# A transformer layer on eight cores: GpSimd's long operations in quarters, and a new program order on four engines

## The edit

GpSimd's weight gain is made in four operations instead of one, and each low part of a 128x2048 tile in four subtractions instead of one; the amounts of data are the same. The programs of GpSimd, ScalarE, VectorE and TensorE, before given by loops and lists, are written out call by call in another order from the z products to the FFN's first tiles; the FFN after that keeps its order. Among the moves: on TensorE the queries come ahead of the last two turns of z, the mixers behind the first head's scores, pooled products earlier among the last heads, and one transpose of `h2` stands ahead of the last product of the output projection. On ScalarE `T_POOL`'s first high part stands ahead of the second tile's key squares, and the high part of `T_FFN + 4` ahead of the root of the FFN's norm. On GpSimd the gain stands ahead of the query heads, and the rope parts of key tiles 1 and 2 ahead of the gain. Some waits are added where the new order would otherwise leave a PSUM bank unguarded. The loads' own program is unchanged.

```diff
-            def gain_weights():
+            def gain_weights(k):
                 s = raw_slot(GAINED_ON_POOL)
-                pool.wait_ge(cols_landed, 16)
-                pool.wait_ge(raw_landed[s], raw_count(GAINED_ON_POOL))
-                w = w_raw[s][:, :].rearrange("p (k c) -> p k c", k=KT // 2)
-                pool.tensor_tensor(w, w, cols[:, C_ATTN + KT // 2:C_ATTN + KT, None]
-                                   .to_broadcast([P, KT // 2, POOLW]), ALU.mult).then_inc(w_gained, 1)
+                if k == 0:
+                    pool.wait_ge(cols_landed, 16)
+                    pool.wait_ge(raw_landed[s], raw_count(GAINED_ON_POOL))
+                w = w_raw[s][:, POOLW * k:POOLW * (k + 1)]
+                c = C_ATTN + KT // 2 + k
+                pool.tensor_tensor(w, w, cols[:, c:c + 1].to_broadcast([P, POOLW]), ALU.mult).then_inc(w_gained, 1)
...
-            def split_lo(n):
-                s, w = raw_slot(n), SIZES[n]
-                pool.wait_ge(w_hi_ready, n + 1)
-                pool.tensor_tensor(w_lo[s][:, 0:w], w_raw[s][:, 0:w], w_hi[hi_slot(n)][:, 0:w].bitcast(F32),
-                                   ALU.subtract).then_inc(w_lo_on_pool, 1)
+            def split_lo(n, part, parts=4):
+                s, w = raw_slot(n), SIZES[n] // parts
+                c = slice(w * part, w * (part + 1))
+                if part == 0:
+                    pool.wait_ge(w_hi_ready, n + 1)
+                last = pool.tensor_tensor(w_lo[s][:, c], w_raw[s][:, c], w_hi[hi_slot(n)][:, c].bitcast(F32),
+                                          ALU.subtract)
+                if part + 1 == parts:
+                    last.then_inc(w_lo_on_pool, 1)
...
             key_rope(0)
+            key_rope(1)
+            key_rope(2)
+            gain_weights(0)
+            gain_weights(1)
+            gain_weights(2)
+            gain_weights(3)
+            key_rope(3)
             query_heads()
-            key_rope(1)
-            gain_weights()
-            key_rope(2)
-            key_rope(3)
             key_rope(4)
-            split_lo(T_POOL + 1)
+            split_lo(T_POOL + 1, 0)
+            split_lo(T_POOL + 1, 1)
+            split_lo(T_POOL + 1, 2)
+            split_lo(T_POOL + 1, 3)
             key_rope(5)
             key_rope(6)
             windows(0)
             key_rope(7)
             windows(1)
+            windows(2)
+            windows(3)
             key_rope(8)
-            windows(2)
-            split_lo(T_MIX)
-            windows(3)
             pad_last_values()
-            for n in ON_POOL[2:]:
-                split_lo(n)
-            pool.wait_ge(mask_landed, 16)
+            split_lo(T_MIX, 0, 1)
+            split_lo(T_OUT, 0)
...
+            split_lo(T_OUT + 3, 2)
+            split_lo(T_OUT + 3, 3)
+            split_lo(T_FFN + 1, 0)
+            split_lo(T_FFN + 1, 1)
+            split_lo(T_FFN + 1, 2)
+            split_lo(T_FFN + 1, 3)
...
+            def square_h2(half):
+                a.wait_ge(h2_ready, half + 1)
+                if half == 1:
+                    a.wait_ge(h2_sq_done, 1)
+                a.activation(gate[:, :], h2[:, 512 * half:512 * (half + 1)], ACT.Square,
+                             accum_out=ss_h[:, half:half + 1]).then_inc(h2_sq_done, 1)
...
             split_hi(T_QB)
+            zT_high(2)
             split_hi(T_QB + 1)
             take_z(7)
             square_rows(4)
             take_z(8)
+            square_rows(6)
             zT_high(3)
-            square_rows(6)
+            take_queries(0)
+            factor_roots()
+            take_queries(1)
+            key_squares(0)
             zT_high(4)
...
-            key_squares(0)
+            query_squares()
+            key_root(0)
             values(0)
-            key_root(0)
+            split_hi(T_POOL, block=0)
             key_squares(1)
             query_roots()
-            split_hi(T_POOL, block=0)
+            split_hi(T_POOL, block=1)
+            kT_high(0)
+            key_squares(2)
             values(1)
-            key_squares(2)
-            split_hi(T_POOL, block=1)
             key_root(1)
-            kT_high(0)
             key_root(2)
             split_hi(T_POOL, block=2)
             key_squares(3)
+            split_hi(T_POOL, block=3)
+            kT_high(1)
             values(2)
-            values(3)
             key_root(3)
-            kT_high(1)
             key_squares(4)
-            split_hi(T_POOL, block=3)
             split_hi(T_POOL + 1)
...
+            square_h2(0)
+            split_hi(T_FFN + 3)
+            g_high(4)
+            g_high(5)
+            g_high(6)
+            g_high(7)
+            square_h2(1)
+            split_hi(T_FFN + 4)
+            h2_root()
+            split_hi(T_FFN + 5)
+            silu(0)
...
             def take_max(h):
                 d.wait_ge(scored, h + 1)
+                if h >= 4 and h % 2 == 0:
+                    d.wait_ge(inv_done, (h - 4) // 2 + 1)
                 c = score_at(h)
                 d.tensor_reduce(neg_max[:, h:h + 1], psf[:, c:c + KEYS], AX.X, ALU.max, negate=True)\
...
+            split_lo(T_QB)
+            split_lo(T_QB + 1)
+            z_stats(7)
+            square_rows(5)
+            z_stats(8)
+            square_rows(7)
+            factors()
+            factor_inverses()
+            zT_low(2)
+            zT_low(3)
+            key_sums(0)
+            query_eps()
+            key_norm(0)
+            query_sums()
+            split_pool_lo(0)
+            values_low(0)
+            split_pool_lo(1)
+            zT_low(4)
+            key_sums(1)
+            query_inverses()
...
+            mean_square()
+            split_lo(T_FFN + 3)
+            h2_inverse()
+            split_lo(T_FFN + 4)
+            split_lo(T_FFN + 5)
...
                 if t == 1:
                     pe.wait_ge(zT_lo_ready, 4)
-                    pe.wait_ge(zT_lo_ready, 5)
                 if t >= 3:
                     pe.wait_ge(ks_nope_ready, t - 2)
                     pe.wait_ge(w_kvb_lo_ready, 4)
                     pe.wait_ge(q_taken, 2)
+                if t == 1:
+                    pe.wait_ge(zT_lo_ready, 5)
                 if t >= 2:
                     pe.wait_ge(v_lo_ready, t - 1)
+                if t == NT:
+                    pe.wait_ge(kT_lo_ready, NT + 1)
                 if t == V_EARLY + 1:
                     pe.wait_ge(u_ready, POOL_GROUPS)
                 n = rows_of(t)
                 pe.wait_ge(ks_nope_ready, t + 1)
+                if t == 0:
+                    pe.wait_ge(q_taken, 2)
                 pe.wait_ge(ks_rope_ready, t + 1)
                 if t >= 1:
...
                 n = T_OUT + k // 2
                 wait_w(n)
+                if k == 0:
+                    pe.wait_ge(exp_done, HEADS)
                 g = k % POOL_GROUPS
                 if k < POOL_GROUPS:
                     pe.wait_ge(yp_lo_ready, POOL_GROUPS)
...
                 w_h, w_l = weight(n, slice(c, c + 512))
-                return passes(ps[:, MIXED_BANKS[half], :], y_h, y_l, w_h, w_l, k == 0, k == KT - 1)
...
+                if h == 0 and part == 0:
+                    pe.wait_ge(qT_lo_ready, 2)
+                    pe.wait_ge(mask_landed, 16)
+                    pe.wait_ge(const_r_ready, 2)
+                    pe.wait_ge(ks_nope_ready, NT + 1)
+                    pe.wait_ge(kT_lo_ready, NT + 1)
+                if h == 1 and part == 0:
+                    pe.wait_ge(v_lo_ready, NT)
+                if h >= 2 and part == 0:
+                    pe.wait_ge(exp_done, h - 1)
+                if h >= 5 and part == 0:
+                    pe.wait_ge(summed, h - 4)
+                if h >= 6 and h % 2 == 0 and part == 2:
+                    pe.wait_ge(o_ready, (h - 6) // 2 + 1)
                 c = score_at(h)
                 out = psf[:, c + keys.start:c + keys.stop]
                 q = slice(0, HD)
...
                 n = 3 * h + part
                 pe.wait_ge(probT_lo_ready, n + 1)
+                if part == 0 and h + 1 < HEADS:
+                    pe.wait_ge(exp_done, h + 2)
+                if part == 0 and h >= 2:
+                    pe.wait_ge(summed, h - 1)
                 for i in range(3):
                     t = 3 * part + i
                     last = pe.matmul(ps[:, out_bank(h), 0:2 * P],
             def spread_inverse(pair):
                 pe.wait_ge(inv_ready, pair + 1)
+                if 2 * pair + 2 < HEADS:
+                    pe.wait_ge(exp_done, 2 * pair + 3)
                 pe.matmul(ps[:, INV_BANK, INV_COLS],
                           inv_l[:, :, :].rearrange("p a c -> p (a c)"), ident[:, :],
                           start=True, stop=True).then_inc(inv_done, 1)
...
+            zq_tile()
+            z_tile(5)
+            zq_turn()
+            z_tile(6)
+            z_turn(2)
+            z_tile(7)
+            z_tile(8)
+            queries(0)
+            queries(1)
+            z_turn(3)
+            keys(0)
```

(270 more changed lines are left out.)

903 lines of the change are left out of this document (461 added, 442 removed).

## The computation

```python
z = rms_norm(h, attn_norm_g) @ w_in                      # h: 16 meta tokens, then 1024 tokens, 1024 wide
u_pool, c_q, c_kv, k_rope = jnp.split(z, [512, 896, 1152], axis=-1)
y_pool = multiscale_pool(u_pool, w_pool, pool_scale)     # causal means over 2, 4, 8, 16 rows, minus u; 4 groups
q  = rms_norm(c_q) @ w_q_b                               # 8 heads x 96
kv = rms_norm(c_kv) @ w_kv_b                             # 8 heads x (64 key + 64 value)
# per head: norms of q and k parts, rotary part, causal softmax attention -> y_mla
h = h + jnp.concatenate([y_pool, y_mla], axis=-1) @ w_out
g = rms_norm(h, ffn_norm_g)
h = h + (jax.nn.silu(g @ w_gate) * (g @ w_up)) @ w_down  # 1024 -> 2816 -> 1024
return h[:, 16:]
```

## Where the time went without the edit

| what | value |
|---|---|
| median time of 3 runs | 246.2 us |
| the profiled execution's own time | 245.33 us |
| its span, slowest core | 243.6 us (242.5 to 243.6 over the cores) |
| PE busy | 227.6 us (93%) |
| VectorE (DVE) busy | 195.9 us (80%) |
| ScalarE (ACT) busy | 169.0 us (69%) |
| GpSimd (POOL) busy | 62.2 us (26%) |
| granted TensorE clock | 1.00 in every stretch |
| HBM read | 55.18 MB, 229 GB/s over the span |

### One profiled run, no edit

The page is one execution under the profiler, slowest core; times in us unless marked ns, Lnnn a source line. Parts: engine busy times, 40 slices in busy tenths (PEclk is TensorE's granted clock), DMA queues, the critical chain, the costliest instruction groups (busy, mean ns, idle before and its releaser), DMA issues.

```text
span 243.6 us, 3559 instructions; the slowest of 8 cores (242.5 to 243.6 us)
## 1 busy us (share of the span) xinstructions
PE 227.6 (93%) x1305; PEld 195.1 (80%) x1305; DVE 195.9 (80%) x295; ACT 169.0 (69%) x235; POOL 62.2 (26%) x63
## 2 busy tenths in 40 slices
PE   6789997999989988999999999899999999999994
PEld 6679997898767886789988878688888888888982
DVE  3576995787999977878995789699969969979782
ACT  4666859956885444689996696979739568586630
POOL 1000034028977575006555771000000000000000
PEclk9999999999999999999999999999999999999999
DMA  6999999929100008289309599999999999999602
GB/s 144 268 326 335 275 335 310 301 59 303 46 0 0 4 1 225 122 253 315 125 5 320 194 262 311 331 318 331 344 340 339 331 328 340 338 343 323 253 0 86
DMA packets 10721, 55.93 MB, mean 230 GB/s; under 512 B 1440, under 2 KB 1696, under 8 KB 5456
## 3 DMA queue, kind: packets, MB, share of 16 engines
q1 hardware_dynamic: 10672, 55.67, 70.7%
q0 software_dynamic: 32, 0.03, 0.1%
HBM read 55.18 MB, written 0.52 MB: 229 GB/s over the span
## 4 chain that ended last, share of the span: by engine, by line
PE 63%; DMA 10%; DVE 10%; SPq 7%; ACT 5%; issue 3%; ACTq 0%
PE ps L1511 16%; PE ps L1513 15%; PE ps L1512 15%; DMA x_own<-in_x_own 7%; DVE w_lo L1113 3%; DMA w_raw<-in_w 3%; PE ps L1804 3%; PE ps L1814 3%; PE ps L1672 2%; PE ps L1707 2%; SPq L553 2%; DVE kT_lo L1297 2%; PE ps L1785 1%; SPq L577 1%; PE ps L1782 1%
## 5 line engine op out<-in xcount | busy, mean ns | idle before, releaser
L1113 DVE TENSOR_TENSOR w_lo<-w_raw,w_hi 128x2048 fp32r<-128x2048 f32 x32 | 73.3, 2326 | 7.9 <-ACT w_hi L761 7.9
L761 ACT ACTIVATE w_hi<-w_raw 128x2048 fp32r<-128x2048 f32 (+2 forms) x43 | 72.5, 1723 | 4.4 <-DMA w_raw<-in_w 4.4
L1511 PE MATMUL ps<-w_hi,gT_hi 128*128 128x512 f32 (+1 forms) x96 | 36.6, 381 | 1.4 <-DVE w_lo L1113 0.8
L694 POOL TENSOR_TENSOR w_lo<-w_raw,w_hi 128x2048 fp32r<-128x2048 f32 (+1 forms) x7 | 29.9, 4274 | 27.8 <-ACT w_hi L761 27.8
L1513 PE MATMUL ps<-w_hi,gT_lo 128*128 128x512 f32 (+1 forms) x96 | 35.9, 374 | 0.0
L1512 PE MATMUL ps<-w_lo,gT_hi 128*128 128x512 f32 (+1 forms) x96 | 35.8, 373 | 0.0
L1511 PEld LDWEIGHTS ps<-w_hi,gT_hi 128*128 128x128 f32 x96 | 18.1, 188 | 5.2 <-DVE w_lo L1113 1.3
L1513 PEld LDWEIGHTS ps<-w_hi,gT_lo 128*128 128x128 f32 x96 | 18.1, 188 | 3.4
L1512 PEld LDWEIGHTS ps<-w_lo,gT_hi 128*128 128x128 f32 x96 | 18.1, 189 | 3.1
L1511 PE MATMUL ps<-w_kv_hi,x_hi 128*128 128x288 f32 (+1 forms) x64 | 19.3, 302 | 0.7 <-DVE x_lo L1151 0.4
L1512 PE MATMUL ps<-w_kv_lo,x_hi 128*128 128x288 f32 (+1 forms) x64 | 18.9, 295 | 0.0
(11 more groups left out here) (217 smaller groups left out, 551.5 us busy)
## 6 DMA issues: line engine op xcount, KB each, us to landing
w_raw<-in_w SPq DMA_DIRECT2D x39, 1024.0 KB, 15.1
x_rows<-in_x_rows SPq DMA_DIRECT2D x7, 512.0 KB, 7.7
w_raw<-in_w SPq DMA_DIRECT2D x3, 768.0 KB, 14.6
w_kv_raw<-in_w_kv SPq DMA_DIRECT2D x4, 288.0 KB, 6.1
x_raw<-in_x SPq DMA_DIRECT2D x1, 1104.0 KB, 19.5
x_raw<-in_x SPq DMA_DIRECT2D x2, 512.0 KB, 10.2
x_raw<-in_x SPq DMA_DIRECT2D x1, 1024.0 KB, 13.4
x_raw<-in_x SPq DMA_DIRECT2D x2, 288.0 KB, 6.2
```

The source lines that it names most:

```text
L694: pool.tensor_tensor(w_lo[s][:, 0:w], w_raw[s][:, 0:w], w_hi[hi_slot(n)][:, 0:w].bitcast(F32), ALU.subtract).then_inc(w_lo_on_pool, 1)
L761: last = a.activation(w_hi[hi_slot(n)][:, c], w_raw[s][:, c], ACT.Copy, scale=gain)
L1113: last = d.tensor_tensor(w_lo[s][:, 0:w], w_raw[s][:, 0:w], w_h[:, 0:w].bitcast(F32), ALU.subtract)
L1511: pe.matmul(out, l_h, r_h, start=first, stop=False)
```

## Measured

About level: a run takes 0.48% less time than it did.

The new kernel takes 244.82 us (median of 14 runs, 243.89 to 247.56) beside 246.05 us for the kernel before on the same chip. The ratio is 0.9952, with a 95% interval of 0.9936 to 0.9969: 0.48% or 1.2 us faster. Forecast were 244.7 us and 1.5 us.

A forecast was written before the change was run, and what follows sets the result against it. TensorE was taken to bound the kernel wherever fed, with 6.6 us of idle time before 160 us as ceiling. Terms 1.0 + 1.2 + 0.3 - 1.0 = 1.5 us took 246.2 to 244.7 us, range 242.3 to 247.0.

The forecast's parts named there:

- The entrance: At 140 to 160 us, where TensorE lacks 1.5 us, the new order was to return about 1.0 us.
- the earlier high part: ScalarE's split of the FFN's fifth tile, no longer behind the norm's root; counted within the 1.0 us at 140 to 160 us.
- the 3.47 us of a low part beside GpSimd: VectorE's low part of a weight tile at 145.64 us, beside GpSimd operations of about 4.27 us, given for TensorE's idle time.
- The turn of `h2` block by block: Block-wise turn at 140 to 160 us, counted with the earlier high part in the return of about 1.0 us.
- Pooling and attention: With the mixers behind the first scores, TensorE lacks 3.3 us between 70 and 130 us; 1.2 us was to be won.
- The quarters: GpSimd's work stays the same; shorter holds on VectorE were to win 0.3 us.
- The stall before the first pooling weight: ScalarE and VectorE stand before a weight landing only at 58.95 us, with other work behind it; 1.0 us counted lost.
- the 58.95 us: The time at which the first pooling weight lands, taken for the 1.0 us loss.

## Review

### Why the prediction was right, and which of its steps were wrong

The kernel before took 246.05 us, the new one 244.82 us; forecast were 244.7. The direction and the size were right, the sum behind them only in part: one term holds, one has the right size but mostly by another cause, two were mis-sized, and two were missing. A typical core is here the median of the eight cores of a trace or, over many executions, the median span of the cores at a mean clock of 0.996 or more; and the quarters are GpSimd's gain and low parts, each made in four operations instead of one.

**Main cause.** On a typical core the new kernel is 1.9 us shorter, and the largest single piece is the entrance of the FFN. Before, ScalarE idled 2.04 us for the mean square before it split the FFN's fifth weight tile, VectorE idled 1.64 us for that, and TensorE waited 0.84 us in the end; from the last turn of `h2` to the first turn of the activations took 15.15 us, afterwards 14.00 us. Three pairs of calls do it: ScalarE splits the first FFN tile before the last sums and the fifth before the root, and VectorE makes the mean square before a tile's low part. These three moves alone in the old kernel gave 0.9965 (0.9944 to 0.9986), 0.9 us; undone in the new one they left 0.9982 (0.9972 to 0.9993). The kernel's time is that of the slowest core, and it shows 1.2 us of the 1.9.

**The entrance, forecast 1.0 us: right.** It was 1.15 us on a typical core. The prediction named the earlier high part, no longer behind the root. Its other reason, the 3.47 us of a low part beside GpSimd, did not matter: with the moves alone that part still took 3.54 us, and TensorE's wait was gone all the same. The turn of `h2` block by block, which the prediction counted here, is a gain of its own: a wait of TensorE of 0.61 us for VectorE at 143.81 us, which is still there with the three moves alone, is gone in the new kernel and counts in the next term.

**Pooling and attention, forecast 1.2 us from the new order: right in size, mostly wrong in cause.** From the second query turn to the last turn of `h2` a typical core took 71.80 us before and 70.80 us after, 1.0 us. But with the new order kept and GpSimd's operations whole again it took 71.6 us on all eight cores, so the order alone brought 0.2 us there and the quarters the other 0.8. Quarters alone, in the old order, took 72.15 us, so it is neither by itself. Which of the moves it takes was not taken apart.

**The quarters, forecast 0.3 us by shorter holds on VectorE: mis-sized.** Their worth is no number of its own. In the old order they won some 0.5 us ahead of the entrance, most of it where the gain is made, and lost 0.75 us at the entrance: VectorE came between them, GpSimd's low part of the second FFN tile took 8.31 instead of 5.60 us, and TensorE waited 1.6 us for it. The kernel got slower, 1.0033 (1.0017 to 1.0049). In the new order the gain needs them: with whole operations it was slower than the kernel before, 1.0077 (1.0045 to 1.011), against 0.9952 with them. There, on three of eight cores, GpSimd's gain began just ahead of a VectorE low part of 0.75 us, which then took 4.14 us, and TensorE idled 2.31 us behind it. In these traces the two engines hold each other up for whole operations of the kind that read two tensors in SBUF, so what counts is which operation meets which, and that is set by the order and by how the loads land.

**The stall before the first pooling weight, forecast 1.0 us lost: wrong for a typical core.** It is true that ScalarE and VectorE now stand before a weight that is still on its way. But with the second keys' and the first values' work put back ahead of it, a typical core took the same 18.25 us from the first key turn to the second query turn: idle time of two engines is not lost time while TensorE has work of its own. Over the whole stretch up to the second query turn the new kernel won 0.2 us instead of losing 1.0 us. On a core whose weight lands late the mechanism is real, and the 58.95 us that the prediction took was the latest landing of eight (55.24 the earliest). In the new kernel's trace the slowest core had the latest landing too, 58.65 us; VectorE stood 1.67 us before it, TensorE 0.66 us before the `zT` low part behind it, and the core took 19.07 us for that stretch, 0.9 us more than six of its fellows. No core of that execution fell in clock, and these 0.9 us are enough for the 0.7 us by which its slowest core shows less than the 1.9. With that order put back the kernel gave 0.9942 (0.9913 to 0.9971), no more than noise away from the new one, so the worth in the kernel's time is open.

**Missing: cores that fall in clock.** The time is that of the slowest of eight cores. Before, it lay 0.7 us over a typical core (243.10 and 242.40 us), and 0 to 2% of the cores had a mean granted clock below 0.996. In the new kernel it lay 1.9 us over it (242.90 and 241.00 us): 26 of 104 cores were below, at 242.60 us, and one of those was the slowest in 10 of 13 executions. The new order leaves TensorE idle for about 1.5 us at 52 us, at the last turn of z, where it had been busy without a break. Neither trace of the new kernel has a core that fell, but in the traces of its variants single cores were granted 0.50 of the clock for some 3.4 us behind idle times of 1.85 to 2.41 us, four of them at this very turn. On another chip only 3 of 40 cores fell, and the same kernel gave 0.9928 (0.9908 to 0.9948). Putting the z turns back moved the idle time to 56 us and left 25 of 88 cores below; moving the key turn as well moved it to about 63 us, left 32 of 96 below, and made a typical core 3.0 us faster than before and the time only 0.29%. An idle time of 1.2 to 2.0 us put into the old kernel made it 0.33% slower but only 2 of 80 cores fell, so the idle time is not the whole cause, and what else it takes is open.

**Missing: the loads.** In the first trace 0.4 us of the gain was given back in the FFN. TensorE now starts it 2.3 us earlier, the loads hardly do, and at 225.44 us a tile landed that ScalarE and VectorE were waiting for; TensorE waited 0.4 us. In six later traces of kernels in the new order the stretch from the first turn of the activations to the last addition took 77.3 to 77.45 us, as in the old one (77.4; 77.8 in the first trace of the new kernel), so it is not a steady loss and may hang on how the loads of an execution go. No run was made on it.

That the forecast hit to 0.1 us is thus partly luck: a loss of 1.0 us that a typical core did not have stands in, in the pair of profiled executions, for 0.7 us lost at the slowest core and 0.4 us lost in the FFN.

### What to carry to other kernels

Look for an engine that idles for a small late result (a mean, a root) while a long independent operation stands behind it in its program: three such swaps, put alone into the old kernel, gave 0.35% of this change's 0.48%, and they can be read from the idle times in the timeline. Cutting long operations of GpSimd helps or hurts by what VectorE does at that moment; try it together with the order, never as a fixed bonus. When the time is the slowest of several cores, compare the typical core, the slowest and their clocks apart: an order that wins 3 us on most cores and leaves TensorE idle once for 2 us may show a quarter of it.

### What the runs showed of the hardware

- A 128x128 float32 subtraction on VectorE with both inputs in SBUF, 0.28 us alone, took 2.57 us, and a `scalar_tensor_tensor` of 0.75 us took 4.14 us, each ending within 0.6 us behind the end of GpSimd's operation beside it.
- It works both ways: GpSimd's four quarters took 5.0 to 5.1 us undisturbed (4.6 us whole) and 8.31 us when VectorE's low parts came between.
- A single core's granted clock can fall to 0.50 for some 3.4 us in the midst of a dense program. Cores with a mean clock below 0.996 were 1.6 us longer than a typical core in the new kernel and 2.2 us in the one with the fastest typical core; half the clock for 3.4 us is 1.7 us. In the one with whole GpSimd operations they were 3.05 us longer, but there some also had the wait of 2.31 us.
